# Two transformer blocks on one core: latent norm squares added on VectorE before one product, and the third modulation row of a pair moved ahead of its first gate

### What is the reference?

```python
def mla_project(q_lat, kv_lat, g_qa, w_qb, g_kva, w_kvb):      # q_lat: 384 wide, kv_lat: 256 wide
    q = (rms_norm(q_lat, g_qa) @ w_qb)...
    kv = (rms_norm(kv_lat, g_kva) @ w_kvb)...

def rms_norm(x, g):
    y = xf * lax.rsqrt(jnp.mean(xf * xf, axis=-1, keepdims=True) + EPS)
...
for i in range(DEPTH):
    mod_x = sc @ w_mod[i] + b_mod[i]        # sc = silu(c), 1024 -> 3072
    mod_c = scc @ w_mod[i] + b_mod[i]
...
def merge_branches(...):
    m = (jax.nn.sigmoid(ga) * ((ya * jax.nn.silu(za)) @ w_branch[0])
         + jax.nn.sigmoid(gb) * ((yb * jax.nn.silu(zb)) @ w_branch[1])
         + jax.nn.sigmoid(gc) * ((yc * jax.nn.silu(zc)) @ w_branch[2]))
    return m @ w_o
```

### Which lines change?

Squares: VectorE adds the tiles SQM[1..n-1] into SQM[0], and TensorE multiplies the one sum by the ones. `add_squares` stands ahead of `inverse_root` of the query's latent, and for the keys' latent behind the second rotation. Rows: in layer 0 `rows_beside` gave, of a pair's four rows, two ahead of the first gate, one between the gates and one behind; it now gives three, one and none. In layer 1, with one row for a pair, nothing changes.

```diff
--- before.py
+++ after.py
@@ -566,7 +566,7 @@
                 return [], [], []
             n, per = (1 - b) * (KD // 2) + m0 // 2, len(MERGE_ROWS[l]) // KD
             rows = MERGE_ROWS[l][per * n:per * (n + 1)]
-            here = max(per - 2, 1)
+            here = max(per - 2, 1) if l else per - 1
             return rows[0:here], rows[here:here + 1], rows[here + 1:]
 
         def attention_rows(l, n, window=False):
@@ -1267,12 +1267,10 @@
 
             def latent_sum(l, name, n, T):
 
+                pe.wait_ge(dve_step, at(dve_step, (l, name, "add", n - 1)))
                 ps = open_group((l, name))
-                for i in range(n):
-                    pe.wait_ge(act_out, at(act_out, ((l, name), "sq", i)))
-                    for t0, tn in segs(T):
-                        ins = nc.tensor.matmul(ps[:, t0:t0 + tn], ones, SQM[i][:, t0:t0 + tn], start=i == 0,
-                                               stop=i == n - 1)
+                for t0, tn in segs(T):
+                    ins = nc.tensor.matmul(ps[:, t0:t0 + tn], ones, SQM[0][:, t0:t0 + tn], start=True, stop=True)
                 ins.then_inc(*up(product_ready, (l, name)))
 
             def qr_load(l, t):
@@ -3024,6 +3022,14 @@
                 V.tensor_tensor(x, x, temp[:, :], ALU.add).then_inc(*up(to_pe, done))
                 dve.wait_ge(to_pe, led.count[to_pe.name])
 
+            def add_squares(l, name, n, T):
+
+                for i in range(1, n):
+                    for part in (i - 1, i):
+                        dve.wait_ge(act_out, at(act_out, ((l, name), "sq", part)))
+                    total = SQM[0][:, 0:T]
+                    step(V.tensor_tensor(total, total, SQM[i][:, 0:T], ALU.add), (l, name, "add", i))
+
             def latent_keys(l, head):
 
                 rows = slice(64, P) if head % 2 == 0 else slice(0, 64)
@@ -3200,6 +3206,7 @@
                     apply_norm([(l, "hc", k) for k in range(KD)], XT, scale, shift, None, HH, HL, NT,
                                ((l, "prec"), "rows"), [(1, SEQ, CTX)])
 
+                add_squares(l, "qlb", 3, T)
                 inverse_root((l, "qlb"), RSTD, T)
                 rotate_a(l, 0)
                 for j in range(3):
@@ -3210,6 +3217,7 @@
                     ins.then_inc(*valued((l, "qn", j)))
                 dve.wait_ge(split_value, led.count[split_value.name])
                 rotate_a(l, 1)
+                add_squares(l, "kvlb", 2, NT)
                 window_masks(l)
                 rotate_a(l, 2)
                 inverse_root((l, "kvlb"), RSTDK, NT)
```

### Where does the old version spend its time?

One profiled execution on the slowest core, in us unless ns is written; L12 is line 12 of the kernel. 1 busy time (PEld: TensorE's weight loads), 2 busy tenths in 40 slices (PEclk: granted clock), 3 DMA queues, 4 the chain that ended last, 5 costly groups with the idle time before them and its releaser, 6 DMA issues.

```text
span 3033.3 us, 44660 instructions
## 1 busy us (share of the span) xinstructions
PE 2962.2 (98%) x17911; PEld 2488.6 (82%) x17911; DVE 1560.6 (51%) x2051; ACT 1197.3 (39%) x2017; POOL 1098.3 (36%) x561
## 2 busy tenths in 40 slices
PE   8999999999999999999999999999999999999999
PEld 6877699999998777788888877788888876788887
DVE  5364546563323586622323876477753876454420
ACT  4265431211223455423234445543432446544422
POOL 1302033423344212055456321345554321445543
PEclk9999999999999999999999999999999999999999
DMA  7101024342222233344434212146665312123332
GB/s 233 39 7 43 1 68 141 91 142 67 63 63 70 52 105 90 91 118 107 109 97 119 58 49 59 49 132 186 189 189 154 83 50 58 53 85 96 97 96 90
DMA packets 442377, 279.73 MB, mean 92 GB/s; under 512 B 113610, under 2 KB 419516, under 8 KB 441788
## 3 DMA queue, kind: packets, MB, share of 16 engines
q1 hardware_dynamic: 442172, 276.87, 32.1%
HBM read 274.73 MB, written 2.10 MB: 91 GB/s over the span
## 4 chain that ended last, share of the span: by engine, by line
PE 56%; DVE 3%; POOL 2%; ACT 1%; issue 1%; DMA 0%; DVEq 0%; ACTq 0%; POOLq 0%
PE ps L747 34%; PE ps L1559 4%; PE ps L1067 2%; PE ps L1627 2%; PE ps L1649 2%; PE ps L1620 2%; PE ps L1006 1%; PE ps L1338 1%; PE ps L1694 1%; POOL WL L2644 1%; PE ps L917 1%; PE ps L1368 1%; PE ps L1349 1%; PE ps L1725 1%; PE ps L1594 1%
## 5 line engine op out<-in xcount | busy, mean ns | idle before, releaser
L2644 POOL TENSOR_TENSOR WL<-RAW,WH 128x1024 fp32r<-128x1024 f32 (+2 forms) x335 | 804.2, 2401 | 1507.1 <-ACT WH L1946 1481.2
L747 PE MATMUL ps<-HH,WH 128*128 128x512 f32 (+2 forms) x2080 | 688.2, 368 | 4.6 <-POOL WL L2644 3.5
L747 PE MATMUL ps<-HH,WL 128*128 128x512 f32 (+2 forms) x2080 | 680.9, 365 | 0.0
L747 PE MATMUL ps<-HL,WH 128*128 128x512 f32 (+2 forms) x2080 | 680.8, 364 | 0.0
L1946 ACT ACTIVATE WH<-RAW 128x1024 fp32r<-128x1024 f32 (+2 forms) x335 | 346.4, 1034 | 403.9 <-PE ps L747 263.2
L747 PEld LDWEIGHTS ps<-HH,WH 128*128 128x128 f32 x2080 | 376.1, 188 | 63.0 <-POOL WL L2644 10.6
L747 PEld LDWEIGHTS ps<-HH,WL 128*128 128x128 f32 x2080 | 376.6, 188 | 50.0
L747 PEld LDWEIGHTS ps<-HL,WH 128*128 128x128 f32 x2080 | 377.2, 188 | 48.6
L2984 DVE SCALAR_TENSOR_TENSOR XT<-RAW,CS,XT 128x1024 f32<-128x1024 f32 x77 | 138.0, 1792 | 32.1 <-DMA RAW<-in_w_ada 31.3
L747 PE MATMUL ps<-FH,WH 128*128 128x512 f32 x308 | 120.6, 391 | 1.2 <-POOL WL L2644 1.2
L747 PE MATMUL ps<-FL,WH 128*128 128x512 f32 x308 | 120.0, 390 | 0.0
(11 more groups left out here) (557 smaller groups left out, 5726.3 us busy)
## 6 DMA issues: line engine op xcount, KB each, us to landing
RAW<-in_w_in SPq DMA_DIRECT2D x122, 512.0 KB, 3.8
RAW<-in_w_ada SPq DMA_DIRECT2D x96, 512.0 KB, 3.8
RAW<-in_w_up SPq DMA_DIRECT2D x88, 512.0 KB, 4.0
RAW<-in_w_in SPq DMA_DIRECT2D x72, 256.0 KB, 3.6
RAW<-in_w_mod SPq DMA_DIRECT2D x32, 512.0 KB, 3.6
RAW<-in_w_down SPq DMA_DIRECT2D x32, 512.0 KB, 4.5
WMOD<-in_w_mod SPq DMA_DIRECT2D x8, 1024.0 KB, 13.9
RAW<-in_w_branch SPq DMA_DIRECT2D x16, 512.0 KB, 3.3
```

Source lines behind the costliest of these rows:

```text
L747: ins = nc.tensor.matmul(ps[0:width, c:c + tn], a, b[:, k0 + k, tokens0 + t0:tokens0 + t0 + tn], start=first and k == 0 and i == 0, stop=l ...
L2644: nc.gpsimd.tensor_tensor(wl[:, 0:used], RAW[n % NRAW][:, 0:used], wh[:, 0:used].bitcast(F32), ALU.subtract).then_inc(*up(w_low))
```

### What were the times without the change?

| | us |
|---|---|
| median of three runs | 3037.78 (3034.27 to 3037.84) |
| the profiled execution's own time | 3035.07 |
| its span | 3033.3 |
| TensorE (PE) busy | 2962.2 (98%) |
| VectorE (DVE) busy | 1560.6 (51%) |
| ScalarE (ACT) busy | 1197.3 (39%) |
| GpSimd (POOL) busy | 1098.3 (36%) |

### Did it help?

New time over old: 1.0122, so slower.

| | before | after |
|---|---|---|
| median, us | 3037.81 (4 runs) | 3074.43 (4 runs, 3070.83 to 3080.88) |
| ratio | | 1.0122, 95% interval 1.011 to 1.0133 |
| the profiled execution's own time, its span | 3035.07, 3033.3 | 3080.88, 3079.0 |

The change makes the kernel 36.6 us slower. The profiled execution of after is the slowest of its four runs, so the differences between the two traces add up to 45.7 us, not 36.6.

What follows compares the result with a forecast made beforehand. The prediction took TensorE, busy 98% of the span at full clock, to bound the kernel. Waits of +26 us and +2 us and the squares' -1.7 us made +26 us on a before nearer 3036: 3062 us, range 3044 to 3070.

Steps and rivals of the forecast that it cites:

- The direction: Whole kernel: slower at 0.87, within 0.2% at 0.09, faster by over 0.2% at 0.04.
- the mechanism of the rows: Layer 0 gate pairs: first gate's load waits for the pair's first row, done at 513.34; weight ready 520.7, wanted 517.02.
- the price of a wait: Gate pairs: each of six pairs loses 3.7 us of new TensorE wait, with nothing added for a slower clock.
- the sign of the squares' part: Norm sums of both layers: 7 us of records saved, 5 us taken back by waits for VectorE, net -1.7 us.
- 26 us of waits for six pairs: Pairs m0 = 2, 4, 6 of two branches: 3.7 us each, plus VectorE delays of 1 us or more in some.
- 2 us for the first pair of each branch: First gate pairs of the two branches: 2 us of loss together, added to the six pairs' 26 us.
- the granted clock is full: TensorE: busy 98% of the span at full clock, so only time that it spends or waits counts.
- 7 us of products saved: Norm sums on TensorE: of 34 records at 0.34 us each, 20 go, some 7 us.
- 5 us given back by waits for VectorE: Two later sums, one per layer: they wait for VectorE's additions, which stand behind a rotation; estimated 5 us.

### Why was the prediction wrong?

The forecast was 3062 us, 3044 to 3070; the kernel took 3074.43. The direction and the mechanism of the rows were right; the price of a wait and the sign of the squares' part were wrong.

The main cause is the place of a load in a ring of three. With the third modulation row put ahead of the pair's first gate, the gate's weight is loaded into the place of the pair's first row, and VectorE frees that only after the last gate of the pair before. TensorE then waits 2.3 to 4.7 us for that weight in each of eight places and works at half clock after most of them. With the order of the loads alone changed the kernel took 3072.18 us, 34.1 us more than before; with only the moment changed at which VectorE handles the rows it took no longer (ratio 0.9996, 0.9986 to 1.0005).

The chain from there was read rightly. The prediction took, for the first gate's weight of a pair, 3.87 us from the load's issue to its landing, 1.14 us to the start of GpSimd's low part (the last piece that TensorE needs) and 2.39 us for it, and a new wait of 3.7 us a pair. In a pair of the trace after these are 3.88, 1.13 and 2.34 us, and the wait is 3.57 us. The prediction counted 26 us of waits for six pairs; they are 3.53, 2.34, 3.57, 4.52, 3.26 and 4.60 us, 21.8 in all. It counted 2 us for the first pair of each branch; they wait 4.67 and 2.61 us, of which 1.08 and 0.34 us were there before, so 5.9 us are new. The two terms miss by 4 us each, in opposite directions, and that their total fits is luck: 28 us forecast, 27.7 us of new wait in the eight places, 25.6 us net of waits elsewhere in the stretch that went away (29.6 after, 4.0 before).

The step that failed is the sum: "3.7 us of new wait for a pair" was put down as the whole price of a wait. Around seven of the eight such waits TensorE falls to 1.2 GHz: its pairs of products start 0.64 us apart in place of 0.35, for 2 to 5 us, and the mean granted clock over the pairs is 0.95 where it was 1.00. For the same products it is busy 12.7 us longer (250.29 us, against 237.62); with the 25.6 us of waits that makes the 38.3 us by which the stretch of the pairs grew. That this is part of the price is shown by filling: with the change of the rows alone the kernel took 3074.67 us, and with 31 useless products put into the waits 3065.10 us, its clock over the pairs at 1.00 and the stretch 12.1 us shorter. The prediction said that the granted clock is full, which was true of the kernel before (0.996), and took it over for a kernel with eight longer gaps.

The second step that failed is the price of the squares. The prediction had 7 us of products saved, 5 us given back by waits for VectorE, net 1.7 us won. The change of the squares alone cost 3.9 us (ratio 1.001, 1.0001 to 1.0019). TensorE waited 4.57 and 2.65 us, 7.2 in all, which is already what the products save, and then ran at half clock: four records of the sum took 2.93 us, against 1.45 us at full clock. That this is where the further 3.9 us go is argued from the trace; no run filled these two waits. One part of the wait was not priced: VectorE's addition of 128x768 took 2.98 us while GpSimd ran the low part of a weight, and 0.96 us, with GpSimd idle, in the run that has it ahead of the rotation; that is 2.0 of the 4.57 us. The Trainium skill, "GPSIMD Engine Reference", section "1. Specifications", says that GpSimd's SBUF interfaces are shared with VectorE and contended by VectorE's instructions with two SBUF inputs, as this one. The two durations agree with it; no run changed GpSimd's work alone.

How much the place counts was shown by moving the keys' addition ahead of the second rotation: the kernel took 3031.86 us, 5.1 us less than before (ratio 0.9982, 0.9973 to 0.9991), with no wait for it. So of the prediction's 7 us most can be had, but not where the change put the addition.

Adding up, with the change of the rows alone: the stretch of the pairs is 37.6 us longer than before, 25.4 us of it waits, which stay at full clock, and 12.1 us the half clock, and the kernel loses 37.7 us. The squares' 3.9 us should come on top. In the traces they do: TensorE reaches its first wait for a gate's weight 3.2 us later with the whole change than with the rows alone (449.24 against 446.06). But the medians don't show it: the whole change took 3074.43 us, no more than the rows alone. With intervals of 7 to 9 us in width on each, that is not settled.

Left open: which waits bring a slow stretch. The length of the wait alone doesn't tell. In the trace after, the wait of 2.34 us was followed by products at half speed and the one of 3.26 us was not; with the rows alone one of 2.27 us was followed by full speed (the pair of products starting at 506.11 took 0.61 us, against 1.01 at 509.67 after); and with the order of the loads alone one of 1.80 us was followed by a stretch at half clock 1.5 us later (granted clock 0.50 from 613.4 to 616.6). No run varied the length of a wait by itself.

### What carries over to other kernels?

In a ring of few places, the time at which a load goes out is set by whoever frees the place N units before it, so moving one small load by one position can hand an urgent weight from a consumer that is early to one that is late; write down, for each urgent load, who frees its place and when. On an engine that is busy 98% of the span, new waits of 2 to 5 us cost, in this kernel, about half as much again in half-clocked products (12.1 us on 25.4). Work moved from the bounding engine to a less busy one pays only where it stands early enough in that engine's order: summing the squares on VectorE cost 3.9 us with the keys' addition behind a rotation and won 5.1 us with it ahead.

### What did the runs show of the hardware?

Useless work sped up the slowed kernel: 31 products whose results are overwritten, 27 us of TensorE's time put into waits of 29.9 us, took 9.6 us off its 3074.67, with the granted clock over the pairs at 1.00 in place of 0.95. But 58 of them, 51 us, cost 8.0 us.

A product of a 128x512 float32 tile by the ones leaves two matmul records and takes 0.88 us at full clock: nine products, 18 records, in 7.89 us. Count records, not calls, when pricing such a product from the trace.
